# A decoder layer on eight cores: up products of the seventh feed-forward block made ahead of its norm's factor

### What is the reference?

```python
D_MODEL, BATCH, SEQ, D_FF = 1024, 8, 2048, 2816
def rms_norm(x, g):
    y = xf * lax.rsqrt(jnp.mean(xf * xf, axis=-1, keepdims=True) + EPS)
    return (y * g.astype(jnp.float32)).astype(x.dtype)
...
def swiglu(h, w1, w3, w2):
    return (jax.nn.silu(h @ w1) * (h @ w3)) @ w2
...
        x = x + 0.5 * swiglu(rms_norm(x, ffn1_norm[l]), ffn1_w1[l], ffn1_w3[l], ffn1_w2[l])
        h = rms_norm(x, mix_norm[l])
        z = h @ w_in[l]
        q, k, v, qi, ki, wi, u, g_attn, g_pool = jnp.split(z, SPLIT_POINTS, axis=-1)
...
        y_attn = dsa_attention(q, k, v, qi, ki, wi, topk)
        y_pool = multiscale_pool(u, pool_w[l], pool_b[l], pool_scale[l])
        merged = (jax.nn.sigmoid(g_attn) * (y_attn @ proj_attn[l])
                  + jax.nn.sigmoid(g_pool) * (y_pool @ proj_pool[l]))
        x = x + merged @ w_out[l]
        x = x + 0.5 * swiglu(rms_norm(x, ffn2_norm[l]), ffn2_w1[l], ffn2_w3[l], ffn2_w2[l])
```

### What was edited?

`RAW` takes block 6 in, so that its up products are made from an input without the norm's factor. The probabilities E get three buffers instead of two. The first six of eight matmuls of the first four `wo` tiles of chunk 3 become steps of their own (`wf`), which need six merged tiles instead of eight. TensorE runs 14 matmuls of 128x128 in float32 ahead of everything else. The tables `ORDER` and `BANKS` are new throughout (cut below); in the first line of TensorE's order "d" of block 0 stands behind twelve "e" instead of eight.

```diff
@@ -30,7 +30,9 @@
 FW_SLOTS = 4
 MW_SLOTS = 4
 Q_RING = 5
-RAW = (0, 7)
+E_RING = 3
+EARLY_WO = 4
+RAW = (0, 6, 7)
 FIRST = 2
 XL_AFTER = {1: (2, 6, 9, 13), 2: (26, 26, 27, 28)}
 DOWN = [(0, 4), (4, 8), (8, 12), (12, 16), (16, 20), (20, 22)]
@@ -247,8 +249,8 @@
             last = len(mask_units(t)) - 1
             for jj in range(t + 1):
                 need = [("mx", t, last), ("q3", t)] if jj == 0 else []
-                if e >= 2:
-                    need.append(("pv", e - 2))
+                if e >= E_RING:
+                    need.append(("pv", e - E_RING))
                 yield need, ("qk", e), [("pe", 0.1 + MM), ("act", 1.0), ("dve", 0.66)], (2, 1)
                 e += 1
 
@@ -290,8 +292,12 @@
                     yield [("lm", LOAD_AT[8 + 2 * d, c])], ("gp", m), [("pe", 8 * MM), ("act", 0.62)], (1, 1)
                     yield [], ("pp", m), [("pe", 4 * MM), ("dve", 0.72)] + last, (1, 1)
                     yield from next_mix(8 + 2 * d, c, ("pp", m))
+            if c == 3:
+                for dj in range(EARLY_WO):
+                    yield [("lm", LOAD_AT[23 + dj // 2, c]), ("pa", 29)], ("wf", c, dj), [("pe", 6 * MM)], (1, None)
             for dj in range(8):
-                yield [("lm", LOAD_AT[23 + dj // 2, c]), ("pp" if c < 2 else "pa", 8 * c + 7), ("xb", c, dj // 2)], ("wo", c, dj), [("pe", 8 * MM), ("dve", 0.72)], (1, 1)
+                begun = c == 3 and dj < EARLY_WO
+                yield [("lm", LOAD_AT[23 + dj // 2, c]), ("pp" if c < 2 else "pa", 8 * c + 7), ("xb", c, dj // 2)], ("wo", c, dj), [("pe", (2 if begun else 8) * MM), ("dve", 0.72)], None if begun else (1, 1)
                 if dj % 2:
                     yield from next_mix(23 + dj // 2, c, ("wo", c, dj))
 
@@ -319,59 +325,59 @@
 SILU = {n: s == "1" for n, s in enumerate("11110111111111111111111111111111111111111111111111111111111111111100111111111111111111111111011111111111111111111111111111111111111111111111111110111111111111111111111111111111")}
 ORDER = {
     "pe": (
...
     ),
     "act": (
...
     ),
     "dve": (
...
     ),
     "pool": (
...
     ),
     "sp": (
...
     ),
 }
 BANKS = (
...
 )
 
 
@@ -451,7 +457,7 @@
         above = keep("above", 2048, F32)
         tops = keep("tops", 256, F32)
         mT = keep("mT", 2048, BF16)
-        Eb = keep("E", 2048, BF16)
+        Eb = keep("E", 1024 * E_RING, BF16)
         Rr = [keep("R%d" % i, 512, F32) for i in range(3)]
         scr = keep("scr", 3072, F32)
         yn = keep("yn", 512, BF16).rearrange("p (j b d) -> p j b d", j=4, b=2)
@@ -472,7 +478,7 @@
         pp = es.enter_context(nc.psum_tensor("pp", [128, 4096], F32))
 
         sc = [scb[:, 0:2048], scb[:, 2048:4096]]
-        E = [Eb[:, 1024 * i:1024 * i + 1024] for i in range(2)]
+        E = [Eb[:, 1024 * i:1024 * i + 1024] for i in range(E_RING)]
         nrb = nsq[0]
         posi, posf = scb[:, 2560:2576].bitcast(I32), scb[:, 2576:2592]
 
@@ -597,10 +603,12 @@
                     e.wait_ge(busy[b][0], busy[b][1])
 
             e.wait_ge(g_set, 5)
+            for i in range(14):
+                e.matmul(bank(i % 8)[:, 0:128], lhsT=onesf, rhs=identf, start=True, stop=True)
             mx_no = 0
             for step in PLAN["pe"]:
                 kind = step[0]
-                if kind not in ("u1", "u3", "d", "pv"):
+                if kind not in ("u1", "u3", "d", "pv", "wo"):
                     step = step + BANK[step]
                 if kind == "fr":
                     fb, b = step[1:]
@@ -774,7 +782,7 @@
                     va = vaug[:, 2 * jj + 1:2 * jj + 3, :].rearrange("p b d -> p (b d)")[:, 0:65]
                     for hp in range(2):
                         for j in range(4):
-                            mm = e.matmul(heads(acc[hp])[:, j, :], lhsT=E[no % 2][:, hp * 512 + j * 128:hp * 512 + j * 128 + 128], rhs=va, start=jj == 0 and j == 0, stop=jj == t and j == 3)
+                            mm = e.matmul(heads(acc[hp])[:, j, :], lhsT=E[no % E_RING][:, hp * 512 + j * 128:hp * 512 + j * 128 + 128], rhs=va, start=jj == 0 and j == 0, stop=jj == t and j == 3)
                     mm.then_inc(p_pv, 1)
                     busy[acc[0]] = busy[acc[1]] = (v_yn, t + 1)
                 elif kind == "fin":
@@ -820,16 +828,30 @@
                         mm = e.matmul(bank(b), lhsT=wv[:, c, :], rhs=src[:, c, :], start=c == 0, stop=c == 3)
                     mm.then_inc(p_pa if kind == "pa" else p_pp, 1)
                     busy[b] = (v_m1 if kind == "pa" else v_m2, m + 1)
+                elif kind == "wf":
+                    c4, dj, b = step[1:]
+                    j = LOAD_AT[23 + dj // 2, c4]
+                    if dj % 2 == 0:
+                        e.wait_ge(d_mw[j % MW_SLOTS], 16 * (j // MW_SLOTS + 1))
+                    if dj == 0:
+                        e.wait_ge(v_mg, 8 * c4 + 6)
+                    wv = mix_w(j)[:, dj % 2 * 1024:dj % 2 * 1024 + 1024].rearrange("p (c f) -> p c f", c=8)
+                    take(b)
+                    for c in range(6):
+                        e.matmul(bank(b), lhsT=wv[:, c, :], rhs=mg[:, c, :], start=c == 0, stop=False)
                 elif kind == "wo":
-                    c4, dj, b = step[1:]
+                    c4, dj = step[1:]
+                    begun = ("wf", c4, dj) in BANK
+                    b = BANK["wf" if begun else "wo", c4, dj][0]
                     j = LOAD_AT[23 + dj // 2, c4]
                     if dj % 2 == 0:
                         e.wait_ge(d_mw[j % MW_SLOTS], 16 * (j // MW_SLOTS + 1))
                     if dj == 0:
                         e.wait_ge(v_mg, 8 * c4 + 8)
                     wv = mix_w(j)[:, dj % 2 * 1024:dj % 2 * 1024 + 1024].rearrange("p (c f) -> p c f", c=8)
-                    take(b)
-                    for c in range(8):
+                    if not begun:
+                        take(b)
+                    for c in range(6 if begun else 0, 8):
                         mm = e.matmul(bank(b), lhsT=wv[:, c, :], rhs=mg[:, c, :], start=c == 0, stop=c == 7)
                     mm.then_inc(p_wo, 1)
                     busy[b] = (v_mo, 8 * c4 + dj + 1)
@@ -869,6 +891,8 @@
                     if fb == 0:
                         e.wait_ge(d_cst, 16)
                     e.wait_ge(p_fr, fb + 1)
+                    if fb in RAW[1:]:
+                        e.wait_ge(v_g, 22 * RAW[RAW.index(fb) - 1] + 22)
                     e.activation(out=factor, in_=bank(b), func=AF.Ln, bias=eps, scale=1.0 / D).then_inc(a_fln, 1)
                     e.wait_ge(a_fln, fb + 1)
                     e.activation(out=factor, in_=factor, func=AF.Exp, scale=-0.5).then_inc(a_frb, 1)
@@ -987,10 +1011,10 @@
                 elif kind == "qk":
                     no, b0, b1 = step[1:]
                     e.wait_ge(p_qk, no + 1)
-                    if no >= 2:
-                        e.wait_ge(p_pv, no - 1)
-                    e.activation(out=E[no % 2][:, 0:512], in_=bank(b0), func=AF.Exp, scale=0.125)
-                    e.activation(out=E[no % 2][:, 512:1024], in_=bank(b1), func=AF.Exp, scale=0.125).then_inc(a_e, 1)
+                    if no >= E_RING:
+                        e.wait_ge(p_pv, no - E_RING + 1)
+                    e.activation(out=E[no % E_RING][:, 0:512], in_=bank(b0), func=AF.Exp, scale=0.125)
+                    e.activation(out=E[no % E_RING][:, 512:1024], in_=bank(b1), func=AF.Exp, scale=0.125).then_inc(a_e, 1)
                 elif kind == "fin":
                     t, b = step[1:]
                     if t and t % 4 == 0:
@@ -1390,7 +1414,7 @@
                     if jj == 0:
                         e.wait_ge(a_mT, MASKS_TO[t])
                     e.wait_ge(a_e, no + 1)
-                    e8 = E[no % 2].rearrange("p (h t) -> p h t", h=8)
+                    e8 = E[no % E_RING].rearrange("p (h t) -> p h t", h=8)
                     e.tensor_tensor(out=e8, in0=e8, in1=mT[:, jj * 128:(jj + 1) * 128].unsqueeze(1).to_broadcast([128, 8, 128]), op=ALU.mult).then_inc(v_pt, 1)
                 elif kind == "fin":
                     t = step[1]
@@ -1430,7 +1454,8 @@
                     e.wait_ge(v_m1, m + 1)
                     e.tensor_tensor(out=mg[:, m % 8, :], in0=half_a(m), in1=half_p(m), op=ALU.add).then_inc(v_mg, 1)
                 elif kind == "wo":
-                    ch, dj, b = step[1:]
+                    ch, dj = step[1:3]
+                    b = BANK["wf" if ("wf", ch, dj) in BANK else "wo", ch, dj][0]
                     xv = x_part(1, ch, dj)
                     if dj % 2 == 0:
                         e.wait_ge(d_xb[dj // 2], 16 * ch + 16)
```

More of the change, by code:

```diff
@@ L321 @@
     "pe": (
[L322 to L333, removed]
@@ L334 @@
-        "eeeeeeeeeeeeeeeeeeeeeeeeeeeeeeeeeeee"
+        "eeeeeeeeeeeedeeeeeeeeeeeeeeeeeeeeeeeeeeeeeeeeeeeeeeeeeeeeeeeeeeeeeeeeeeeeeeeeeeeeeeeeeeeeeeeeeeeeeeeeeeeeeeeeeeeedeeeeeeeeeeeeeeeeeeeeeeeeegeeeeeeeeeg"
```

(49 more changed lines are left out.)

9 lines of the change are left out of this document (6 added, 3 removed).

### What does the profiler show before the change?

How to read it: one execution, slowest core, us unless ns; L and a number is a source line. 1 busy time by engine, 2 the same in 40 slices (tenths; PEclk the granted TensorE clock), 3 DMA queues, 4 the chain that set the end, 5 groups by cost and what they waited for, 6 DMA issues and landing times.

```text
span 1448.3 us, 26766 instructions; the slowest of 8 cores (1442.2 to 1448.3 us)
## 1 busy us (share of the span) xinstructions
PE 1407.1 (97%) x7800; PEld 633.3 (44%) x7800; DVE 976.9 (67%) x1772; ACT 875.2 (60%) x1522; POOL 286.3 (20%) x475
## 2 busy tenths in 40 slices
...
DMA packets 63211, 221.74 MB, mean 153 GB/s; under 512 B 7136, under 2 KB 7392, under 8 KB 63072
## 3 DMA queue, kind: packets, MB, share of 16 engines
...
## 4 chain that ended last, share of the span: by engine, by line
PE 89%; DMA 6%; DVE 2%; issue 2%; ACT 1%; POOL 0%; DVEq 0%; ACTq 0%; POOLq 0%
PE pp L637 20%; PE pp L625 20%; PE pp L653 19%; PE pp L798 7%; PE pp L833 4%; PE pp L820 4%; DMA fw<-ffn_up 3%; PE pp L695 3%; PE pp L741 2%; PE pp L763 2%; PE pp L777 2%; PE pp L722 2%; DMA mw<-mix_w 2%; PE pp L674 1%; DMA xs<-x 1%
## 5 line engine op out<-in xcount | busy, mean ns | idle before, releaser
L625 PE MATMUL pp<-hT,fw 128*128 128x512 bf16 x1408 | 344.9, 382 | 18.7 <-DVE hT L1106 13.7
L637 PE MATMUL pp<-hT,fw 128*128 128x512 bf16 x1408 | 343.3, 381 | 0.0
L653 PE MATMUL pp<-gT,fw 128*128 128x512 bf16 x1408 | 328.0, 379 | 1.3 <-DMA fw<-ffn_down 1.1
L625 PEld LDWEIGHTS pp<-hT,fw 128*128 128x128 bf16 x1408 | 132.7, 98 | 183.8 <-issue 39.6
L960 ACT ACTIVATE R<-pp,wabs 128x512 f32<-128x512 f32 (+3 forms) x304 | 181.9, 636 | 42.1 <-PE pp L742 28.4
L637 PEld LDWEIGHTS pp<-hT,fw 128*128 128x128 bf16 x1408 | 133.7, 98 | 163.2 <-issue 16.2
L653 PEld LDWEIGHTS pp<-gT,fw 128*128 128x128 bf16 x1408 | 130.1, 98 | 160.2 <-issue 19.8
L1457 POOL DMA_DIRECT2D fw<-ffn_up x176 | 96.0, 546 | 513.7 <-PE pp L637 435.4
L1297 DVE SCALAR_TENSOR_TENSOR sc<-R,wsgn,sc 128x512 f32<-128x512 f32 (+3 forms) x266 | 177.5, 679 | 14.0 <-ACT R L960 9.1
L1134 DVE SCALAR_TENSOR_TENSOR gT<-th,pp 128x512 bf16<-128x512 f32 x128 | 86.9, 682 | 75.7 <-ACT th L886 56.0
L1394 DVE TENSOR_TENSOR E<-E,mT 128x1024 bf16<-128x1024 bf16 x136 | 93.7, 693 | 58.6 <-ACT E L993 55.1
...
...
## 6 DMA issues: line engine op xcount, KB each, us to landing
fw<-ffn_up POOLq DMA_DIRECT2D x176, 512.0 KB, 7.7
...
mw<-mix_w POOLq DMA_DIRECT2D x4, 400.0 KB, 10.5
```

The source lines that it names most:

```text
L625: mm = e.matmul(bank(b), lhsT=wv[:, c, :], rhs=hT[:, c, :], start=c == 0, stop=c == 7)
L637: mm = e.matmul(bank(b), lhsT=wv[:, c, :], rhs=hT[:, c, :], start=c == 0, stop=c == 7)
L653: mm = e.matmul(bank(b), lhsT=fslot[i % FW_SLOTS][:, q % 16 * 128:q % 16 * 128 + 128], rhs=gT[:, f, :], start=f == 0, stop=f == 21)
```

### What were the times without the change?

| | |
|---|---|
| median of 3 runs | 1462.15 us (1461.04 to 1667.2) |
| the profiled execution | 1450.16 us |
| its span, slowest core | 1448.3 us |
| TensorE (PE) busy | 1407.1 us, 97% |
| VectorE (DVE) busy | 976.9 us, 67% |
| ScalarE (ACT) busy | 875.2 us, 60% |
| chain that ended last | PE 89%, DMA 6%, DVE 2%, issue 2%, ACT 1% |
| granted TensorE clock, core means | 0.993 to 0.996 |

### What was expected?

TensorE, busy 97% of the span, was taken to bound the kernel. Opening 7 us, last projections 2, warm-up 0.5 and other waits 1 sum to 10.5 us, from 1462.15 to about 1452 us, range 1445 to 1461.

### What happened to the run time?

Change in run time: -1.1%.

The changed kernel took 1448.61 us (median of 5 runs) against 1464.71 us for the kernel before (median of 5), a ratio of 0.9893 with a 95% interval of 0.9851 to 0.9934. Run again on another chip it came to 0.9887 (0.9866 to 0.9908), where the kernel before took 1449.82 us: a gain of 1.1%, 16 us.

What follows compares the result with a forecast made beforehand.

Steps and rivals of the forecast that it cites:

- the opening of the seventh block: Where block 6 opens: raw products made ahead of the factor win 7 of 10 us of idle time and lost clock.
- The rival: Opening of block 6, from the experiments: the third buffer of E and the new orders cause the gain; no chance given.
- The last projections: Projections waiting 2.4 us for the merged tile: six of eight matmuls of four tiles ahead of that win 2 us.
- The warm-up: At the front: perhaps 1.5 us from faster first up matmuls, counted as 0.5 us because TensorE waits for weights.
- the last term: Other waits, about 11 us in small pieces: new orders and a third buffer of probabilities may win 1 us net.
- VectorE's 30 us: Seventh block: a raw unit takes three VectorE operations of 0.69 us instead of one, 30 us over the block.
- The strongest way to the other side: Seventh block: VectorE's added operations delay attention's mask products and bank releases, TensorE stops longer, 1468 us; no chance of its own.

### Why was the prediction right and where it was wrong?

The forecast was a gain of 10.5 us, to 1452 us; measured were 16 us, to 1448.61 us, inside the range of 1445 to 1461. The kernel before measured 1464.71 us over its five runs instead of the 1462.15 us from which the sum started.

**The main cause is the one forecast.** The largest piece of the gain, 9.3 us, comes from the opening of the seventh block, between the last projections of chunk 2 and the block's first down matmul, where raw products fill the gaps between attention's steps. With the first two units put back behind those steps, and everything else of the change kept, the kernel took 11.5 us more (ratio 0.9966 against 0.9887); the stretch grew from 115.1 to 126.9 us, TensorE's idle time in it from 1.4 to 8.1 us and its loss to the clock from 0 to 5.1 us. A part of this may be the put-back order's own doing, as it is 2.3 us longer there than the kernel before. That the input is ready without the factor is not enough: it was ready in that kernel too. The rival, that the third buffer of probabilities does it, fell as far as it was tried: given to the kernel before by itself it changed nothing (0.9997, 0.9987 to 1.0007); the new orders with two buffers were not run.

**The size of that term was too low.** The forecast found 6.1 us idle and 4 us of lost clock in the opening and took 7 of these 10 us, since PSUM banks would run out before the factor came. The trace shows 9.3 us won, with 1.6 us of idle time left and no fall of the clock. TensorE waited for no bank of a raw product there, and the order asked little of them: one unit of sixteen matmuls, in four pieces of four, ran before the factor was first applied, not the two or three forecast. I had also left out that eight scalings of the input leave the chain behind the factor; they ended 6 us behind its arrival in the kernel before.

**The last projections were sized at 2 us and are worth about 4.** Without the early matmuls (and without the warm-up) the kernel took 4.6 us more; of these 4.1 lie between block 6's first down matmul and the end of the projections: 2.8 us idle and 1.4 us of lost clock. The trace before showed a wait of 2.4 us and I counted only that. The Trainium skill (TensorE: Matmul & The Clock Gate, Why this matters for your kernels) warns against long idle gaps between bursts of matmuls, as one of them takes the clock back to half. Here shorter ones did it too: in the kernel before, no gap in the opening of block 6 was over 1.4 us, and the clock fell to half there on all six cores with complete records. But it did not always: with the third buffer alone two of six cores kept it full through the same gaps (6.6 us idle in all), and two of six kept it behind the gap of 2.9 us before the whole projections.

**The warm-up was sized at 0.5 us, and no gain of it reaches the end of the front.** The 65th up matmul began 0.5 to 0.6 us earlier with it (32.3 and 32.4 us against 32.9 on the same chip), but kernels with it took 144.0 and 141.6 us to block 1's first matmul, the one without 142.5 us. It did bring the clock up (full at 11 us), but between 11.0 and 16.6 us TensorE was busy only 2.2 us, waiting for the input, and from 16.6 us it ran at half clock just when the dense work began. The same section of the Trainium skill advises to warm up with matmuls before a benchmark; here the trace shows that the warmth has to be kept until the real matmuls are dense. In the trace of the kernel with the two units put back two of six cores did keep it (full from 12.0 and 12.3 us on): their 65th up matmul came at 30.5 us, the other four's at 32.5 to 34.1.

**The step that failed is the last term: that new orders and a third buffer of probabilities "may win 1 us net" of about 11 us of small waits.** On three cores of the first chip everything outside the opening and the projections won 7.0 us: the stretch between block 1's first up and first down matmul shrank from 110.1 to 104.8 us, the long middle up to the last projections of chunk 2 from 864.3 to 860.9 us, and the front grew by 1.7 us. On the second chip the same places won 1.5 to 4.4 us, since the front grew by 4.6 to 7.0 us there (141.6 to 144.0 us against 137.0 of a kernel with the old front). With 9.3 and 4.1 us for the other two places, about 3 us make the 16 us that were timed, and 7.0 the 20.4 us of those three cores. Three terms missed the same way, and the time still fell inside the range because that reached 7 us below the forecast. What I had taken for small pieces held one wait of 3.5 us at 148 us on core 5, with half clock behind it (4.0 us in the mean of the cores), and I never priced that clock.

The two mixing-weight loads that the new order issues at 22 and 25 us instead of 107 and 139 us move this wait: with them put back, the stretch behind block 1's first matmul took 109.0 us of the old 110.1, but block 0's first down matmul came at 96.8 us instead of 100.2 to 103.4 us, as with the old front (95.1 to 96.6). So they explain most of why the front takes longer up to there, and at block 1's first down matmul the two ways are level (248.4 us against 244.3 to 249.8). With them put back the kernel was timed some 5 us slower (0.9921 against 0.9887), on another chip and with overlapping intervals, so what they are worth at the end is open. What in the orders of the middle won its 3.4 us is open too; idle time fell there from 6.4 to 4.0 us. It is not the third buffer alone (864.0 us with it) and not the early loads (861.1 us with them late).

**VectorE's 30 us cost nothing that shows in the block, with the order it was given.** A raw unit takes three operations of VectorE instead of one, which the forecast priced at 30 us more work. VectorE was busy 25 us more over the span, and 14.0 of 15.9 us in the opening, but TensorE never waited for a raw product's bank in this block. The strongest way to the other side, that these operations hold up the banks and TensorE stops for longer, forecast at 1468 us, is real nevertheless: with the same raw block laid by hand into the kernel before's orders and banks the kernel took 1485.27 us (ratio 1.0240). TensorE idled 35.3 us there instead of 6.2, most of all in waits for banks that VectorE had yet to read, while VectorE idled 36.4 us in waits for products.
